# The first group's token selection split by pairs of experts

## What was changed

The first group's selection is made per pair of experts. Eight groups remain, but each now covers four blocks and the 128 columns of one pair, where it covered two blocks and all 256 columns. Groups 0 to 3 are the first pair's, 4 to 7 the second's. Three groups stand ahead of the first quarter, which waits for two of them to be moved; two stand behind it, ahead of the second quarter, which waits for four; three stand behind the second quarter, ahead of the gates and the third quarter. The list of PSUM banks and VectorE's moves follow. Later groups of tokens are selected as before.

```diff
-    FIRST_BANKS = (7, 2, 5, 1)
+    FIRST_BANKS = (7, 2, 5, 1, 7, 5, 7, 5)
...
         def first_select(j):
 
             if j >= 4:
-                pe.wait_ge(htg_moved, j - 3)
-            select(0, j, FIRST_BANKS[j % 4])
+                pe.wait_ge(htg_moved, (1, 3, 5, 6)[j - 4])
+            t0 = j // 4 * 2 * CAP
+            for i in range(4):
+                c = 4 * (j % 4) + i
+                q0 = c // RUN * RUN * P
+                ins = mm(PS[:, FIRST_BANKS[j], i * P:(i + 1) * P], XG[0][:, q0 + c % RUN:q0 + RUN * P:RUN],
+                         SR[:, t0:t0 + 2 * CAP], True, True)
+            ins.then_inc(htg_turned, 1)
...
                 if starts:
-                    for j in range(5):
+                    for j in range(3):
                         first_select(j)
-                    pe.wait_ge(htg_moved, 4)
+                    pe.wait_ge(htg_moved, 2)
...
                 up(k, 0, 0, g0_used)
                 if starts:
-                    for j in range(5, 8):
+                    for j in range(3, 5):
                         first_select(j)
-                    pe.wait_ge(htg_moved, 8)
+                    pe.wait_ge(htg_moved, 4)
...
                 up(k, 0, 1, gate_done)
                 if starts:
+                    for j in range(5, 8):
+                        first_select(j)
                     first_gates()
+                    pe.wait_ge(htg_moved, 8)
...
         for j in range(8):
             dve.wait_ge(htg_turned, j + 1)
-            pair_out(0, j, FIRST_BANKS[j % 4])
+            c0, t0 = 4 * (j % 4), j // 4 * 2 * CAP
+            dve.tensor_tensor(HTG[0][:, c0:c0 + 4, t0:t0 + 2 * CAP],
+                              PS[:, FIRST_BANKS[j], :].rearrange("p (c t) -> p c t", c=4),
+                              ln2R[:, c0:c0 + 4].unsqueeze(2).to_broadcast([P, 4, 2 * CAP]),
+                              ALU.mult).then_inc(htg_moved, 1)
```

## What the kernel has to compute

```python
def _hier_moe(h, ...):                 # h = RMSNorm(x), 288 x 2048
    g_top = argmax(h @ w_rg + b_rg)    # one of 4 groups for each token
    top_v, top_i = top_k(le_g, 2)      # two of the 4 experts of that group
    ...
    a = einsum('nd,edf->nef', h, w_gate)     # 16 experts, 2048 -> 512
    b = einsum('nd,edf->nef', h, w_up)
    hid = silu(a) * b * gates
    y = einsum('nef,efd->nd', hid, w_down)   # 512 -> 2048
```

## Where the time went without the edit

| | |
|---|---|
| median of 3 runs | 1038.93 us (1036.13 to 1038.97) |
| the profiled execution: its time, its span | 1041.82 us, 1039.9 us |
| TensorE matmul busy | 943.9 us, 91% of the span |
| TensorE weight loads busy | 456.8 us, 44% |
| VectorE busy | 264.6 us, 25% |
| read from memory | 329.71 MB |
| chain that ended last | TensorE 72%, DMA 24% |

### One profiled run, no edit

The page is one execution under the profiler, slowest core; times in us unless marked ns, Lnnn a source line. Parts: engine busy times, 40 slices in busy tenths (PEclk is TensorE's granted clock), DMA queues, the critical chain, the costliest instruction groups (busy, mean ns, idle before and its releaser), DMA issues.

```text
span 1039.9 us, 10198 instructions
## 1 busy us (share of the span) xinstructions
PE 943.9 (91%) x4425; PEld 456.8 (44%) x4425; DVE 264.6 (25%) x377; ACT 135.4 (13%) x301; POOL 46.6 (4%) x85
## 2 busy tenths in 40 slices
PE   6999999999999999999977899996889778997895
PEld 3444434444445666777754334432343223432331
DVE  1105999673143330101133101101011100111001
ACT  4201111121024441000010010001000010100000
POOL 0002100101110000000000000000000000000000
PEclk8999999999999999999987999999999899999998
DMA  9955699954959997419537999999999999999991
GB/s 343 380 187 190 226 404 400 355 189 151 294 225 350 352 363 284 146 45 407 197 135 304 382 373 421 420 422 423 421 420 423 420 422 422 420 422 422 412 396 79
DMA packets 81041, 339.19 MB, mean 326 GB/s; under 512 B 7332, under 2 KB 11278, under 8 KB 56624
## 3 DMA queue, kind: packets, MB, share of 16 engines
q1 hardware_dynamic: 61263, 296.45, 71.8%
q10 hardware_dynamic: 15808, 33.84, 8.7%
q0 software_dynamic: 3920, 8.19, 2.2%
HBM read 329.71 MB, written 12.24 MB: 329 GB/s over the span
## 4 chain that ended last, share of the span: by engine, by line
PE 72%; DMA 24%; DVE 1%; issue 1%; ACT 1%; POOL 0%; SPq 0%; POOLq 0%; DVEq 0%
PE PS L872 70%; DMA ring<-in_w_up 10%; DMA ring<-in_w_gate 4%; DMA ring<-in_w_down 2%; DMA aux<-in_w_up 2%; DMA X<-in_cache_k 2%; DMA aux<-in_w_down 2%; DMA ring<-in_w_in 1%; PE PS L953 1%; DMA x_scr<-Z 1%; DMA X<-x_scr,pidx 1%; PE PS L1153 1%; DVE Z L1763 0%; DVE HT L1763 0%; PE PS L1043 0%
## 5 line engine op out<-in xcount | busy, mean ns | idle before, releaser
L872 PE MATMUL PS<-ring,HT 128*128 128x512 f32 (+2 forms) x1184 | 375.4, 606 | 11.6 <-DMA ring<-in_w_up 6.8
L872 PE MATMUL PS<-ring,Z 128*64 128x512 f32 (+2 forms) x912 | 240.9, 588 | 26.8 <-DMA ring<-in_w_up 7.1
L872 PEld LDWEIGHTS PS<-ring,HT 128*128 128x128 f32 (+2 forms) x1184 | 141.4, 157 | 210.2 <-issue 209.1
L872 PEld LDWEIGHTS PS<-ring,Z 128*64 128x64 f32 (+1 forms) x912 | 84.3, 141 | 150.5 <-issue 145.6
L872 PE MATMUL PS<-HT,ring 128*128 128x288 f32 x512 | 128.4, 409 | 0.6 <-issue 0.6
L872 PEld LDWEIGHTS PS<-HT,ring 128*128 128x128 f32 x512 | 96.0, 190 | 33.4 <-issue 8.2
L872 PE MATMUL PS<-aux,Z 128*64 128x512 f32 (+2 forms) x208 | 72.5, 525 | 3.3 <-DMA ring<-in_w_down 1.7
L872 PE MATMUL PS<-Z,X 128*128 128x256 f32 x128 | 41.2, 455 | 10.7 <-DMA X<-x_scr,pidx 5.0
L872 PEld LDWEIGHTS PS<-Z,X 128*128 128x128 f32 x128 | 32.7, 325 | 27.1 <-issue 13.0
L1823 DVE TENSOR_TENSOR Z<-Z,PS 128x512 f32<-128x512 f32 x8 | 5.5, 687 | 144.5 <-PE PS L872 144.5
L1763 DVE TENSOR_TENSOR Z<-PS,ln2R 128x512 f32<-128x512 f32 x16 | 11.1, 692 | 121.6 <-PE PS L872 121.6
(11 more groups left out here) (208 smaller groups left out, 541.9 us busy)
## 6 DMA issues: line engine op xcount, KB each, us to landing
ring<-in_w_gate SPq DMA_DIRECT2D x27, 2048.0 KB, 21.3
ring<-in_w_up SPq DMA_DIRECT2D x25, 2048.0 KB, 22.0
ring<-in_w_down SPq DMA_DIRECT2D x23, 2048.0 KB, 22.5
ring<-in_w_in ACTq DMA_DIRECT2D x12, 2048.0 KB, 16.5
ring<-in_w_o SPq DMA_DIRECT2D x8, 2048.0 KB, 12.9
ring<-in_cache_v SPq DMA_DIRECT2D x8, 1536.0 KB, 7.6
ring<-in_cache_v SPq DMA_DIRECT2D x32, 384.0 KB, 8.6
aux<-in_w_gate SPq DMA_DIRECT2D x5, 2048.0 KB, 24.7
```

The lines of the kernel that those rows point to most:

```text
L872: return pe.matmul(out, lhsT, rhs, start=start, stop=stop, skip_group_check=True)
```

## Timing with the edit

The kernel now needs 0.67% more time.

The kernel after takes 1044.49 us (median of 9 runs, 1039.68 to 1048.06), the kernel before 1038.28 us (9 runs, 1034.5 to 1041.64). The ratio is 1.0067 with a 95% interval of 1.0046 to 1.0087: slower, by 4.8 to 9.0 us of 1038.28.

A forecast was written before the change was run, and what follows sets the result against it. TensorE was taken as the bound before the weight queue fills: 64 passes at 15.1 us are 4.7 over 10.4, less some 0.3 of waits, so 1038.9 + 4.4 = 1043.3 us, range 1038 to 1046.5.

The forecast's parts named there:

- the mechanism: First group's selection on TensorE: strided loads pace the passes, so 64 passes instead of 32 delay third quarter and end by 4.4 us.
- The reading of the load row: Selection's strided weight loads: 308 to 330 ns each, one every 0.236 us, taken as the load's own pace.
- The dense pace beside it: 128-column passes with dense weights, put at 0.13 us each from 12 in 1.60 us.
- The sum: First group's selections: 64 passes take 15.1 us, 4.7 us over the 10.4 before; some 0.3 us of waits go.
- 0.3 us of waits: Waits within the 10.4 us of selections, such as for VectorE at the second quarter; some 0.3 us was to go.
- The places: Quarter starts on TensorE: first about 1 us earlier, the second too, third some 4.4 us later behind three groups and gates.
- That nothing gives the time back: Weight queue behind the third quarter: refills follow its delay, and the end moves by as much, 4.4 us.
- The earlier refills of the first two quarters: Weight slots of the first two quarters: refilled earlier, as the first starts about 1 us earlier and the second too.
- The rival: Selection: strided loads only queue behind 256-column passes; 64 passes take 8.5 us plus about 1; about 1038 us; within 0.3%: 0.34.

## Looking back

### Why the prediction was right

The prediction was 1043.3 us, 4.4 us more than before, in a range of 1038 to 1046.5; measured were 1044.49 us, a ratio of 1.0067 (1.0046 to 1.0087). Against the 1038.28 us of before in the same runs that is 6.2 us (4.8 to 9.0), so the mechanism came out as argued and the step was put somewhat too small.

The main cause is the doubled number of strided weight loads. The first group's selection reads each block's 128 columns with a step of four words; in this form a load follows another every 0.234 us, and at full clock a pass of 128 columns waits for its load as one of 256 does. A float32 product is two passes here, each with its own load; the split turned 32 passes into 64, and the selection grew from 9.87 to 15.74 us. With the split put alone into the kernel before, in the old order, the kernel took 1044.57 us (1.0061 of before, 1.0041 to 1.0081), a loss as large. With as many blocks of the kernel after read densely, and nothing else changed, a load followed another every 0.111 us at full clock and the kernel took 1036.6 us (0.9988 of before, 0.9964 to 1.0013).

- The reading of the load row, that loads of 308 to 330 ns, started 0.236 us apart, show the load's own pace and not a queue behind the products, was the step that everything hung on. It held: halving the columns left 12 passes at 3.07 us where they had taken 3.17, and dense loads of the same number lasted 192 ns. The dense pace beside it, put at 0.13 us from a stretch of 12 passes in 1.60 us, had that stretch's fill in it; the loads alone show 0.111. The Trainium skill, page "SBUF — State Buffer", section "Door 1: The DMA port swizzle", says that the on-chip memory reads at full bandwidth within a 16-byte line and pays for each crossing to a new one, and names four float32 words as how far one can step for free. A step of four words puts each column into a 16-byte line of its own, and here it is not free: 0.234 against 0.111 us a load.
- The sum: 64 passes were put at 15.1 us and took 15.74; at 0.234 us each they are 14.98, and each of the three stretches took about 0.25 us more. Against that, 0.3 us of waits was to go, and the wait for VectorE ahead of the second quarter, 0.78 us before, went whole.
- The places: the first of the quarters that the experts are worked in was to start about 1 us earlier and the second too, and the third 4.4 us later. Counted from the first selection they came 0.84 and 0.86 us earlier and 5.0 us later.
- That nothing gives the time back: the refill behind the first pair's down product was issued 6.36 us later, 100 us further on the weight queue was late by 6.35 us, and from that refill to the end both kernels took 427.1 us. The earlier refills of the first two quarters bought nothing; their loads had landed by 589 us and the DMA engines idled until 597 us, waiting for the third quarter.
- What the sum left out is the granted clock behind the gates. In the profiled executions TensorE's granted clock fell there to its lower level (0.50, 1.2 GHz) for longer after than before, behind a wait of 1.5 us in both, and 33 passes from the third quarter's start took 10.27 instead of 9.21 us. That is 1.1 of the 6.1 us by which the stretch from the gather to that refill grew (59.57 to 65.66 us); the other 5.0 us stand without it. In the kernel after with the gates worked out earlier, so that the wait was 0.56 us, the drop was absent from the profile and the time 1040.41 us. But it was absent also from the profiles of three kernels that kept the wait of 1.5 us, so what makes the clock drop, how often it does, and its part of the median stay open.
- The rival, that strided loads only queue behind wide products and run at the dense pace, would have given about 1038 us. Strided loads did not do so; dense ones did, and that kernel took 1036.6 us.

### What to carry to other kernels

A product that is split by columns loads its weights again for each part: before the split, put the load's pace, read from the starts of successive loads, beside the pace of the narrower product. Where the weights are read with a step, take that load from a row with the same step, since dense loads of the same size came twice as fast here (0.111 against 0.234 us). Bringing the first quarter forward by 0.8 us bought nothing, as a later one on the same engine set the last refill ahead of a full queue.

### What the runs showed of the hardware that was not expected

The strided loads kept their pace at either level of the granted clock. In the kernel after, 24 passes took 5.87 us at the stage's start, where the granted clock was 0.50 and rose on the way, and 5.87 us again in the last stretch, at 1.00. In that kernel with the gates worked out earlier, nearly the whole first stretch (545.21 to 551.08 us) lies in the low clock, and it took 5.87 us too. With dense loads 24 passes took 5.49 us at 0.50 and 3.10 us at 1.00. Busy time by stretch (granted clock third from the end), two rows each of the kernel after, of the one with the gates earlier, and of the one with dense loads:

```profile
552.00:555.00 3.00, 1.52 (x6) 1.52 (x7) 0.15 (x1) 0.00 (x0) 0.79 (x1) 0.50 0.34 87
...
579.00:582.00 3.00, 3.00 (x14) 3.00 (x14) 1.38 (x2) 0.00 (x0) 0.00 (x0) 1.00 0.87 341
```

```profile
549.00:550.00 1.00, 1.00 (x6) 1.00 (x6) 0.65 (x1) 0.00 (x0) 0.00 (x0) 0.50 1.07 451
550.00:551.00 1.00, 1.00 (x6) 0.89 (x4) 0.04 (x1) 0.00 (x0) 0.00 (x0) 0.60 1.01 426
```

```profile
552.00:555.00 3.00, 3.00 (x16) 2.94 (x14) 1.25 (x2) 0.00 (x0) 0.00 (x0) 0.50 0.97 407
...
570.00:573.00 3.00, 3.00 (x20) 1.73 (x17) 0.24 (x1) 0.00 (x0) 0.00 (x0) 1.00 1.02 431
```

The dense loads of the first stretch, by form (ns min/median/max, first and last start):

```profile
L872 PEld LDWEIGHTS PS<-Z,X x24: 286/333/333, 549.8 to 554.6; 128*128 128x128 f32 x24
```

A strided load lasted 329 ns at either clock; a dense one lasted 333 ns at 0.50, one every 0.21 us, and 192 ns at 1.00, one every 0.111 us. So at 0.50 dense loads gained little over strided ones, and the saving of a dense read appeared only once the clock was full.

The Trainium skill, page "TensorE: Matmul & The Clock Gate", section "LDWEIGHTS (loading the stationary operand)", puts a load's time in ns at its columns over 1.2, whatever the depth: by estimate 107 ns for 128 columns. The pace of the dense loads at full clock, 0.111 us, agrees with that; the strided 0.234 us does not, and there the measurement decides.
